# A fourth slot in the ring of weight blocks, two slots fewer in the ring of gathered expert rows

## The chip, the cores and the metric

The kernel runs on one NeuronCore of a Trainium2 chip. The metric is the device time of one execution in microseconds, as the median over runs. All data is float32.

## What is computed

One layer of a hybrid encoder over 1024 tokens of width 1024, followed by a mixture of single-neuron experts (PEER) and a gated embedding. Cut to what matters here:

```python
u = rmsnorm(h, mix_norm)
proj = u @ w_in                       # 1024 x 4880, cut into three head groups
y_a = mixer_a(...)                    # sliding-window attention, 8 heads
y_b = mixer_b(...)                    # Mamba-2: conv over x/B/C (1536 columns), chunked scan, gate z
y_c = mixer_c(...)                    # chunked attention with a learned distance bias
h = h + concatenate([y_a, y_b, y_c]) @ w_out        # 2048 x 1024
# PEER: for each token, 8 heads x 16 chosen experts of 16384
q = rmsnorm(h, ffn_norm) @ w_query                  # 1024 x 2048, scored against sub keys, top 16
ue, ve = take(expert_u, idx), take(expert_v, idx)   # 128 rows of 4 KB of each per token
h = h + einsum("te,ted->td", gelu(einsum("td,ted->te", u2, ue)) * gates, ve)
h = h + sigmoid(rmsnorm(h, ple_norm) @ w_gate) * (p @ w_proj)
```

The rows taken from `expert_u` and `expert_v` are 1024 x 128 x 4 KB of each, over 1 GB in all, and their indices are known only when a token's scores are there.

## The kernel before, in words

**Tiles and groups.** Tokens lie in 8 tiles of 128; a group is two tiles. The "front" of a group is everything up to the PEER scores: norm, projections by `w_in`, the three mixers, `w_out`, second norm, queries and scores. The front of group 0 runs first, alone. The fronts of groups 1 to 3 run beside the gathers of earlier tiles.

**Slots.** The PEER part is a sequence of 1024 slots (8 tiles x 128 chosen experts). In slot n GpSimd issues one indirect DMA that gathers, for the 128 tokens of a tile, one row each of `peer_u` (`gather_u`, L978), and 44 slots later one of `peer_v` (`gather_v`, L992). Each gather moves 128 rows of 4 KB. VectorE reduces a gathered u row set against the normalised tokens (`dot`, L1746); TensorE adds four v row sets at a time into PSUM with 8 matmuls (`values`, L2199).

**The rings.** The gathered u rows go into `u_ring` with RU = 8 slots, the v rows into `v_ring` with RV = 8. `gather_u(n)` waits until the dot 8 gathers back is done (`u_free`); `gather_v(n)` waits until the values step that read its slot is done (`v_free`, counted in steps of four). GpSimd issues u and v gathers alternately and in order, so a wait for one holds back the other. From u gather 720 on (GROW_U), when the last front is over, its space (the tensor `front`) serves as more slots: MORE_U = 4 and MORE_V = 8, so u has 12 slots and v 16.

**Weight blocks.** The projections read 1 MB blocks of weights through a ring of RW = 3 slots (`wr`), 35 blocks a group: 1 for the keys and values of mixer a, 8 for the other projections, 6 for the conv channels (`U_X`), 4 for z, 8 of `w_out`, 8 of `w_query`. SyncE issues the loads: after the step that ends block u it waits for that step and loads block u + RW (`load_block`, L728). Blocks are 512 rows x 512 columns, except the first and the six conv blocks, which are all 1024 rows x 256 columns and so have lines of 1 KB in DRAM. `x_project` (L2056) computes conv channels 128 at a time, 12 steps a group, with one block for two steps.

**Order.** Each engine runs the same list of steps, `whole_program`: the slots, with the steps of the fronts, of score selection and of the final gate placed between them by a table of costs (`PACE`). `begin` loads the first blocks and the small constants. At slot 708 SyncE comes to the step `g_load` (`gate_weights`), which loads the 4 MB of `ple_w_gate` and 1 MB of `ple_w_proj` over the space of the weight ring and what follows it; it waits for the last scores to be computed and to be stored in DRAM.

Of the kernel before, what the change touches and what calls it, by code (L numbers as in the profile page):

```python
# [12 lines left out]
P = 128  # L13
SEQ, D = 1024, 1024
TILES = SEQ // P
DCH = D // P
# [11 lines left out]
C_HEADS, C_WIDTH, C_BAND = 8, 512, 5  # L28
# [6 lines left out]
PH, PK, PKD, TOPK = 8, 128, 256, 16  # L35
KK = PH * TOPK

GT = 2
GROUPS = TILES // GT
NG = GT * P  # L40
RW, UNIT, WCH = 3, 512, 4
RU, RV, Q = 8, 8, 4
STEPS = P // Q

MORE_U, MORE_V = 4, 8
GROW_U, GROW_V = 720, 680
EDGE = 4
LAG = 12
# [5 lines left out]
LAST = TILES - 1  # L54
QUERY_UNITS = 4


LATER = dict(PE=0, ACT=0, DVE=0, SP=0)

PROJECTED = ("aq", "ck", "cq", "cv")
U_AKV, U_P, U_X, U_Z, U_O, U_Q, UNITS = 0, 1, 9, 15, 19, 27, 35
# [120 lines left out]
def o_steps(g):  # L184
    return [("o", g, c, part) for c, part in o_order(g)]
# [245 lines left out]
class Trunk:  # L431


    def __init__(self, nc, ctx, io):
        self.nc, self.ctx = nc, ctx
        sb = lambda name, shape, dt=F32: ctx.enter_context(nc.sbuf_tensor(name, shape, dt))
# [50 lines left out]
        self.c_sum = sb("c_sum", [P, GT, C_HEADS])  # L487


        self.front = sb("front", [P, 28176])  # L490
        cut = lambda at, n: self.front[:, at:at + n]
        self.wr = cut(0, 6144).rearrange("p (r c n) -> p r c n", r=RW, n=UNIT)
        self.wr_tall = cut(0, 6144).rearrange("p (r c n) -> p r c n", r=RW, n=2 * P)
        self.uT = cut(6144, 2048).rearrange("p (c n) -> p c n", n=NG)
        self.seg = cut(6144, 2048).rearrange("p (h l) -> p h l", l=P)
        self.yT = cut(8192, 4096).rearrange("p (c n) -> p c n", n=NG)
        self.kT_c = cut(12288, 3072).rearrange("p (a t n) -> p a t n", a=4, n=P)
        self.v_c = cut(15360, 3072).rearrange("p (t n) -> p t n", n=C_WIDTH)
        in_yT = lambda at, n: cut(8192 + at, n)
        arena = lambda at, n: cut(18432 + at, n)  # L500

        self.x_in = in_yT(2048, 2048).rearrange("p (b n) -> p b n", n=D)
        self.a_logits = in_yT(0, 1024).rearrange("p (b s n) -> p b s n", b=2, s=2)
# [30 lines left out]
        self.gain_row = arena(5120, 1024)  # L534
        self.h = arena(6144, 2048).rearrange("p (t n) -> p t n", n=D)

        self.sub = cut(12288, 2048).rearrange("p (h d) -> p h d", d=P)
        self.sub_T = cut(15360, 2048).rearrange("p (h k) -> p h k", k=PK)
        self.head_row = in_yT(0, REL_SIZE)[0:C_HEADS]
        self.ext = in_yT(320, C_NEAR + P)[0:C_HEADS]  # L540
        self.neg = in_yT(1216, 512)
# [8 lines left out]
        self.p_T = cut(19712, PLE).rearrange("p (c n) -> p c n", n=P)  # L550


        self.v_more = cut(19968, MORE_V * D).rearrange("p (b n) -> p b n", n=D)
        self.u_more = [cut(10240 + b * D, D) for b in range(MORE_U)]


        self.u_ring = sb("u_ring", [P, RU, D])
# [39 lines left out]
        w_in, w_out, w_query = io["w_in"][0], io["w_out"][0], io["peer_w_query"][0]  # L597
        z0, x0, c0 = A_QKV, A_QKV + B_WIDTH, A_QKV + B_IN
        rows = WCH * P
        parts = lambda w, at: [w[half * rows:(half + 1) * rows, at:at + UNIT].rearrange("(c p) n -> p c n", p=P) for half in range(2)]  # L600
        self.akv_src = w_in[:, A_WIDTH:A_QKV].rearrange("(c p) n -> p c n", p=P)
        self.blocks = [self.akv_src]
        for at in [0, c0 + C_WIDTH, c0, c0 + 2 * C_WIDTH]:
            self.blocks += parts(w_in, at)
        for j in range(6):
            self.blocks.append(w_in[:, x0 + 2 * P * j:x0 + 2 * P * (j + 1)].rearrange("(c p) n -> p c n", p=P))
        for j in range(2):
            self.blocks += parts(w_in, z0 + UNIT * j)

        self.o_chunks = [0, 12, 4, 8]  # L610
        for c in range(2):
# [7 lines left out]
        for g in range(GROUPS):  # L619
            t = g * GT + GT - 1  # L620
            ends = ([("p", g, "akv", 1)] + [("p", g, unit, half) for unit in PROJECTED for half in range(2)]
                    + [("x", g, 2 * j + 1) for j in range(6)] + [("z", t, u) for u in range(2) for half in range(2)]
                    + o_steps(g) + [("p", g, f"q{u}", half) for u in range(QUERY_UNITS) for half in range(2)])
            for i, step in enumerate(ends):
                self.block_end.setdefault(step, []).append(g * UNITS + i)
# [50 lines left out]

        return self.seg_early[t].rearrange("p b (h l) -> p (b h) l", l=P) if t < GT else self.seg

    def block(self, u):

        i = u % UNITS
        return (self.wr_tall if i == U_AKV or U_X <= i < U_Z else self.wr)[:, u % RW]

    def block_src(self, u):

        g, i = divmod(u, UNITS)
        if U_O <= i < U_Q:
            c, part = o_order(g)[i - U_O]
            i = U_O + 4 * c + part
        return self.blocks[i]  # L690
# [14 lines left out]
def sync_program(nc, sp, k, io):  # L705
    x = io["x"][0]
# [4 lines left out]
    def filled(key):  # L711
        b = k.bank[key]
        sp.wait_ge(k.filled[b.place], b.n + 1)
# [5 lines left out]
    def load_block(u):  # L719
        if u >= RW:  # L720
            end = next(step for step, blocks in k.block_end.items() if u - RW in blocks)
            if end in k.half_no:
                sp.wait_ge(k.w_free, k.half_no[end] + 1)
            elif end[0] in ("p", "o"):
                filled((*end[:3], GT - 1))
            else:
                filled(end)
        sp.dma_start(k.block(u), k.block_src(u)).then_inc(k.w_in[u % RW], 16)  # L728

    def load_x(t):  # L730
        sp.dma_start(k.x_in[:, t % 2, :], rows(x, t)).then_inc(k.x_here[t % 2], 16)

    def column(dst, src, n, sem):
        sp.dma_start(dst, src.rearrange("(c p) -> p c", p=n), allow_slow_non_contiguous=True).then_inc(sem, 16)
# [4 lines left out]
    def begin():  # L739
        load_x(0)  # L740
        load_x(1)
        load_block(0)
        column(k.mix_gain[:], io["mix_norm"][0], P, k.mix_in)
        load_block(1)
        load_block(2)
        sp.dma_start(k.sub, io["peer_sub_keys"][0].rearrange("h s k d -> k (h s) d")).then_inc(k.sub_in, 16)
        sp.dma_start(k.head_row, io["c_rel_bias"][0]).then_inc(k.row_in, 16)
        for j, name in enumerate(["a_q_norm", "a_k_norm", "c_q_norm", "c_k_norm"]):
            for half in range(2):
                column(k.qk_gain[half * HD:(half + 1) * HD, j:j + 1], io[name][0], HD, k.gains_in)  # L750
        sp.dma_start(k.sink[:], io["a_sinks"][0].partition_broadcast(P)).then_inc(k.gains_in, 16)
        column(k.out_gain[:, 0:4], io["a_out_norm"][0], P, k.gains_in)
        column(k.out_gain[:, 4:12], io["b_out_norm"][0], P, k.gains_in)
        column(k.out_gain[:, 12:16], io["c_out_norm"][0], P, k.gains_in)
        column(k.ple_gain[:], io["ple_norm"][0], P, k.gains_in)
# [92 lines left out]
        sp.dma_start(k.tile_io[:], rows(k.un_all, t)).then_inc(k.un_here, 16)  # L848

    def gate_weights():  # L850
        for lt in range(GT):
            filled(("q_s", LAST - GT + 1 + lt, QUERY_UNITS - 1))
            sp.wait_ge(k.sc_out[lt], 16 * GROUPS * QUERY_UNITS)
        sp.dma_start(k.wg, io["ple_w_gate"][0].rearrange("(c p) n -> p c n", p=P)).then_inc(k.wg_in, 16)
        sp.dma_start(k.wp, io["ple_w_proj"][0].rearrange("(c p) n -> p c n", p=P)).then_inc(k.wg_in, 16)

# [10 lines left out]
    def store(t):  # L867
# [5 lines left out]
        for half in range(2):  # L873
            sp.wait_ge(k.g_done, t + 1 + half)
            sp.dma_start(rows(k.out, t)[:, half_of(half)], k.hg[:, t % 2, half_of(half)]).then_inc(k.stored, 16)

    begin()
    for step in whole_program(LATER["SP"]):
        kind, *at = step
# [10 lines left out]
        elif kind == "c_bias":  # L890
            g, i = at
# [3 lines left out]
        elif kind == "c_s":  # L895
            g, half, n = at
            i = half * 4 + n // GT
# [971 lines left out]
def tensor_program(nc, pe, k):  # L1869
    mm, turn = nc.tensor.matmul, nc.tensor.transpose  # L1870
# [3 lines left out]
    def open_(key):  # L1874

        b = k.bank[key]
        for place, count in b.waits:
            pe.wait_ge(k.copied[place], count)
        return again(key)
# [9 lines left out]
    def block(g, i):  # L1889
        u = g * UNITS + i  # L1890
        pe.wait_ge(k.w_in[u % RW], 16 * (u // RW + 1))
        return k.block(u)

    def cols(t):
        return slice(t % GT * P, (t % GT + 1) * P)
# [154 lines left out]
        last.then_inc(k.pv_done, 1)  # L2050

    def x_project(g, c):
        w = block(g, U_X + c // 2)
        ps, filled = open_(("x", g, c))
        for j in range(DCH):
            last = mm(ps[:, 0:NG], w[:, j, c % 2 * P:(c % 2 + 1) * P], k.uT[:, j, :], start=(j == 0), stop=(j == DCH - 1))  # L2056
        last.then_inc(filled, 1)

    def dt(g):
# [187 lines left out]
    for step in whole_program(LATER["PE"]):  # L2247
# [25 lines left out]
        elif kind == "c_v":  # L2273
            c_v(*at)
        elif kind == "x":
            x_project(*at)
        elif kind == "dt":
            dt(*at)
# [83 lines left out]
```

## Time and profile before

| | |
|---|---|
| median of 3 runs | 3605.48 us (3596.02 to 3606.29) |
| profiled execution | 3605.48 us, span 3603.7 us, mean granted clock 0.802 |
| TensorE matmuls busy | 2481.4 us, 69% of the span |
| VectorE busy | 2188.7 us, 61% |
| GpSimd busy | 1953.9 us, 54% |
| ScalarE busy | 831.9 us, 23% |
| DMA | 1309.61 MB, mean 363 GB/s |

The span is the time from the first to the last instruction that the profile shows. Busy times are sums over the span; GpSimd's is that of issuing gathers. The DMA share of a stretch is the mean busy share of the 16 DMA engines; overlapping packets can take it a little above 1.

### The profile page before, as it was taken

The numbers are of one execution on the slowest core, as the hardware profiler recorded it, in microseconds if no ns is written. First come the engines' busy times: TensorE is split into PE (matmuls) and PEld (weight loads), VectorE is DVE, ScalarE is ACT, GpSimd is POOL, SyncE is SP. The second block draws the span as 40 slices with busy tenths as digits, with TensorE's granted clock in tenths as the row PEclk, the third lists the DMA queues.
The fourth block names the chain that finished last, engine by engine and source line by source line (L and its number), as shares of the span: only waits on it lengthen the run. The fifth ranks groups of instructions, "written<-read, shape, count | busy, mean of one in ns | idle before, by whom it ended". The sixth has DMA issues, their size and how long they took to land.

```text
span 3603.7 us, 33993 instructions
## 1 busy us (share of the span) xinstructions
PE 2481.4 (69%) x10840; PEld 1191.9 (33%) x10840; DVE 2188.7 (61%) x5382; ACT 831.9 (23%) x2020; POOL 1953.9 (54%) x2064
## 2 busy tenths in 40 slices
PE   8999687858867667576777768667635544545657
PEld 5754354433333444322333444323211111111112
DVE  1345867674556866765556767765556657565740
ACT  2442333241132222411132222311111111011110
POOL 0001555554556656555656656655566666666663
PEclk9999798879988877788988877788857667667768
DMA  6437999889999999999999999999999999999996
GB/s 202 149 116 285 369 398 390 326 332 401 405 402 400 402 367 375 379 366 406 407 403 400 400 379 387 397 366 407 405 380 409 401 389 382 382 389 377 380 383 244
DMA packets 438791, 1309.61 MB, mean 363 GB/s; under 512 B 53704, under 2 KB 105040, under 8 KB 436952
## 3 DMA queue, kind: packets, MB, share of 16 engines
q0 software_dynamic: 294912, 1073.87, 76.6%
q1 hardware_dynamic: 143704, 233.57, 17.9%
q8 instruction: 89, 1.46, 0.2%
q14 instruction: 86, 0.70, 0.1%
HBM read 1281.38 MB, written 29.44 MB: 364 GB/s over the span
## 4 chain that ended last, share of the span: by engine, by line
PE 26%; DMA 20%; issue 16%; DVE 16%; POOL 12%; another core or an unknown queue 6%; ACT 3%; SPq 1%; POOLq 0%; DVEq 0%; ACTq 0%
DMA v_ring<-peer_v,idx_v 11%; DVE u_ring L1746 7%; PE ps L2199 6%; PE ps L1937 5%; POOL v_ring L992 5%; POOL u_ring L978 5%; DMA u_ring<-peer_u,idx_u 4%; PE ps L2132 3%; PE ps L2121 2%; DVE front L1746 1%; PE ps L2024 1%; PE ps L2056 1%; POOL front L992 1%; DMA front<-peer_u,idx_u 1%
## 5 line engine op out<-in xcount | busy, mean ns | idle before, releaser
L1746 DVE CUSTOM_DVE_ANT_0 u_ring<-u_ring,ps 128x1024 f32<-128x1024 f32 x920 | 1101.6, 1217 | 448.0 <-DMA u_ring<-peer_u,idx_u 310.1
L992 POOL DMA_INDIRECT v_ring<-peer_v,idx_v x848 | 805.2, 949 | 827.9 <-PE ps L2199 429.5
L978 POOL DMA_INDIRECT u_ring<-peer_u,idx_u x920 | 879.7, 956 | 650.8 <-DVE idx_u L1731 317.2
L2199 PE MATMUL ps<-v_ring,spread 128*32 128x512 f32 x3392 | 599.3, 806 | 483.8 <-DMA v_ring<-peer_v,idx_v 306.0
L1937 PE MATMUL ps<-front 128*128 128x512 f32 x1024 | 461.7, 607 | 3.5 <-ACT front L1245 2.1
L2199 PEld LDWEIGHTS ps<-v_ring,spread 128*32 128x32 f32 x3392 | 123.0, 132 | 784.7 <-issue 774.8
L2199 PE MATMUL ps<-front,spread 128*32 128x512 f32 x704 | 181.5, 835 | 189.8 <-issue 117.4
L1937 PEld LDWEIGHTS ps<-front 128*128 128x128 f32 x1024 | 195.3, 195 | 272.6 <-issue 270.3
L2132 PE MATMUL ps<-front 128*128 128x512 f32 x512 | 230.3, 606 | 5.2 <-DMA front<-w_out 4.7
L992 POOL DMA_INDIRECT front<-peer_v,idx_v x176 | 166.8, 948 | 102.6 <-remote 49.0
L2056 PE MATMUL ps<-front 128*128 128x256 f32 x768 | 187.2, 398 | 8.4 <-DVE a_max L1521 4.2
L2056 PEld LDWEIGHTS ps<-front 128*128 128x128 f32 x768 | 149.0, 200 | 62.5 <-issue 42.6
L2230 PE MATMUL ps<-front 128*128 128x512 f32 x256 | 132.8, 671 | 48.8 <-issue 41.1
L2132 PEld LDWEIGHTS ps<-front 128*128 128x128 f32 x512 | 97.9, 195 | 141.2 <-issue 135.5
L1746 DVE CUSTOM_DVE_ANT_0 front<-front,ps 128x1024 f32<-128x1024 f32 x104 | 124.3, 1217 | 28.8 <-DMA front<-peer_u,idx_u 18.2
L1555 DVE CUSTOM_DVE_ANT_0 front<-ps,front 128x640 f32<-128x640 f32 (+2 forms) x64 | 42.1, 658 | 155.5 <-PE ps L2024 83.8
L2199 PEld LDWEIGHTS ps<-front,spread 128*32 128x32 f32 x704 | 34.3, 133 | 305.2 <-issue 304.6
L2121 PE MATMUL ps<-front 128*128 128x512 f32 x256 | 119.8, 623 | 0.0
L978 POOL DMA_INDIRECT front<-peer_u,idx_u x104 | 97.9, 942 | 31.7 <-issue 30.2
L2024 PE MATMUL ps<-front 64*128 64x128 f32 x480 | 90.9, 347 | 26.8 <-issue 13.3
L2034 PE MATMUL ps<-ident,front 128*128 128x128 f32 x240 | 49.9, 341 | 71.7 <-ACT front L1135 41.4
L2024 PEld LDWEIGHTS ps<-front 64*128 64x128 f32 x480 | 78.3, 246 | 54.1 <-issue 48.1
(254 smaller groups left out, 3035.3 us busy)
## 6 DMA issues: line engine op xcount, KB each, us to landing
front<-w_in SPq DMA_DIRECT2D x76, 1024.0 KB
front<-w_out SPq DMA_DIRECT2D x32, 1024.0 KB
front<-peer_w_query SPq DMA_DIRECT2D x32, 1024.0 KB
u_ring<-peer_u,idx_u POOLq DMA_INDIRECT x920
v_ring<-peer_v,idx_v POOLq DMA_INDIRECT x848
front<-x SPq DMA_DIRECT2D x16, 512.0 KB
scores<-front SPq DMA_DIRECT2D x32, 256.0 KB
s_in<-scores SPq DMA_DIRECT2D x64, 128.0 KB
```

The source lines that it names most:

```text
L978: nc.gpsimd.indirect_dma_start(row, None, io["peer_u"][0], bass.IndirectOffsetOnAxis(ap=k.idx_u[:, t % 2, j:j + 1], axis=0)).then_inc(here ...
L992: nc.gpsimd.indirect_dma_start(row, None, io["peer_v"][0], bass.IndirectOffsetOnAxis(ap=k.idx_v[:, m % 2, column:column + 1], axis=0)).the ...
L1555: nc.vector.tensor_tensor_reduce(out=k.c_logits[:, o % 2, 0:n], in0=ps[:, 0:n], in1=k.c_bias[:, i % 2, C_KEYS - n:], scale=1.0, scalar=NEG ...
L1746: nc.vector.tensor_tensor_reduce(out=row, in0=row, in1=k.un_ps, scale=1.0, scalar=0.0, op0=ALU.mult, op1=ALU.add, accum_out=k.dots[:, t % ...
L1937: last = mm(ps, k.uT[:, half * WCH + c, cols(t)], w[:, c, :], start=(half == 0 and c == 0), stop=(half == 1 and c == WCH - 1))
L2024: last = mm(ps[:, n * P:(n + 1) * P], k.qT_c[side, i // 2, cols(t)], k.kT_c[side, i // 2, kt % 6, :], start=True, stop=True)
L2034: last = turn(ps[:, j * P:(j + 1) * P], k.c_logits[:, (first + n) % 2, at:at + P], ident)
L2056: last = mm(ps[:, 0:NG], w[:, j, c % 2 * P:(c % 2 + 1) * P], k.uT[:, j, :], start=(j == 0), stop=(j == DCH - 1))
L2121: last = mm(ps, k.uT[:, c, cols(t)], w[c // WCH][:, c % WCH, :], start=(c == 0), stop=(c == DCH - 1))
L2132: last = mm(ps, k.yT[:, k.o_chunks[part] + j, cols(t)], w[:, j, :], start=(part == 0 and j == 0), stop=(part == 3 and j == WCH - 1))
L2199: last = mm(k.acc_ps[32 * j:32 * j + 32, half * 512:(half + 1) * 512], centres[:, at:at + 32], row[:, half * 512:(half + 1) * 512], start= ...
L2230: last = mm(ps[:, half * 512:(half + 1) * 512], k.fT[:, c, :], k.wg[:, c, half * 512:(half + 1) * 512], start=(c == 0), stop=(c == DCH - 1))
```

## The change

The ring of weights gets a fourth slot (RW = 4), and the u ring loses two (RU = 6); `front` grows by the 2048 floats a partition by which `u_ring` shrinks, and all that lies in `front` behind the weights moves by 2048. In the last part MORE_U is 5, so u has 11 slots instead of 12. The six conv blocks of 1024 rows x 256 columns become six of 512 x 512, like the others; `x_project` now needs two blocks for four channel steps and both are freed after the fourth. `begin` loads block 3 ahead of the remaining constants. `gate_weights` waits for the last query projection alone, since the gate weights now cover only the ring and the transposed tokens.

```diff
-RW, UNIT, WCH = 3, 512, 4
-RU, RV, Q = 8, 8, 4
+RW, UNIT, WCH = 4, 512, 4
+RU, RV, Q = 6, 8, 4
-MORE_U, MORE_V = 4, 8
+MORE_U, MORE_V = 5, 8
-        self.front = sb("front", [P, 28176])
+        self.front = sb("front", [P, 30224])
-        self.wr = cut(0, 6144).rearrange("p (r c n) -> p r c n", r=RW, n=UNIT)
-        self.wr_tall = cut(0, 6144).rearrange("p (r c n) -> p r c n", r=RW, n=2 * P)
-        self.uT = cut(6144, 2048).rearrange("p (c n) -> p c n", n=NG)
+        self.wr = cut(0, 8192).rearrange("p (r c n) -> p r c n", r=RW, n=UNIT)
+        self.wr_akv = cut(0, 8192).rearrange("p (r c n) -> p r c n", r=RW, n=2 * P)
+        self.uT = cut(8192, 2048).rearrange("p (c n) -> p c n", n=NG)
...
-        self.u_more = [cut(10240 + b * D, D) for b in range(MORE_U)]
+        self.u_more = [cut(10240 + b * D, D) for b in range(4)] + [cut(20480 + MORE_V * D, D)]
...
-        for at in [0, c0 + C_WIDTH, c0, c0 + 2 * C_WIDTH]:
+        for at in [0, c0 + C_WIDTH, c0, c0 + 2 * C_WIDTH] + [x0 + UNIT * j for j in range(3)] + [z0 + UNIT * j for j in range(2)]:
             self.blocks += parts(w_in, at)
-        for j in range(6):
-            self.blocks.append(w_in[:, x0 + 2 * P * j:x0 + 2 * P * (j + 1)].rearrange("(c p) n -> p c n", p=P))
-        for j in range(2):
-            self.blocks += parts(w_in, z0 + UNIT * j)
-                    + [("x", g, 2 * j + 1) for j in range(6)] + [("z", t, u) for u in range(2) for half in range(2)]
+                    + [("x", g, 4 * j + 3) for j in range(3) for half in range(2)] + [("z", t, u) for u in range(2) for half in range(2)]
...
+        load_block(3)
         sp.dma_start(k.sink[:], io["a_sinks"][0].partition_broadcast(P)).then_inc(k.gains_in, 16)
     def gate_weights():
-        for lt in range(GT):
-            filled(("q_s", LAST - GT + 1 + lt, QUERY_UNITS - 1))
-            sp.wait_ge(k.sc_out[lt], 16 * GROUPS * QUERY_UNITS)
+        filled(("p", GROUPS - 1, f"q{QUERY_UNITS - 1}", GT - 1))
     def x_project(g, c):
-        w = block(g, U_X + c // 2)
+        w = [block(g, U_X + c // 4 * 2 + half) for half in range(2)]
         ps, filled = open_(("x", g, c))
         for j in range(DCH):
-            last = mm(ps[:, 0:NG], w[:, j, c % 2 * P:(c % 2 + 1) * P], k.uT[:, j, :], start=(j == 0), stop=(j == DCH - 1))
+            last = mm(ps[:, 0:NG], w[j // WCH][:, j % WCH, c % 4 * P:(c % 4 + 1) * P], k.uT[:, j, :], start=(j == 0), stop=(j == DCH - 1))
```

## Rows read from the trace of the kernel before

**Rows 1.** The page: busy times, DMA queues, gathers and dots.

```profile
PE 2481.4 (69%) x10840; PEld 1191.9 (33%) x10840; DVE 2188.7 (61%) x5382; ACT 831.9 (23%) x2020; POOL 1953.9 (54%) x2064
...
q0 software_dynamic: 294912, 1073.87, 76.6%
...
L1746 DVE CUSTOM_DVE_ANT_0 u_ring<-u_ring,ps 128x1024 f32<-128x1024 f32 x920 | 1101.6, 1217 | 448.0 <-DMA u_ring<-peer_u,idx_u 310.1
```

**Rows 2.** Windows: stretch, sum, then busy by engine, PEclk, DMA share, GB/s.

```profile
330.00:420.00 90.00, 58.97 (x204) 33.52 (x203) 86.50 (x224) 26.87 (x68) 48.66 (x52) 0.81 0.98 367
...
750.00:810.00 60.00, 36.73 (x179) 21.19 (x179) 53.07 (x109) 23.10 (x52) 31.23 (x33) 0.73 0.82 298
810.00:1500.00 690.00, 509.14 (x2387) 262.22 (x2386) 434.69 (x1091) 172.59 (x422) 395.69 (x418) 0.83 1.01 393
1500.00:1560.00 60.00, 33.09 (x172) 18.37 (x175) 54.97 (x114) 18.79 (x41) 34.99 (x35) 0.70 0.90 337
...
2310.00:2370.00 60.00, 33.78 (x177) 17.11 (x177) 58.55 (x123) 19.60 (x43) 37.42 (x37) 0.70 0.97 366
...
2640.00:3570.00 930.00, 485.00 (x1912) 139.99 (x1912) 539.00 (x1278) 117.90 (x280) 618.01 (x650) 0.70 1.00 388
```

**Rows 3.** Waits of GpSimd, 320 to 2640 us: total, times, longest.

```profile
POOL v_ring L992 <- PE ps L2199: 426.6, 101, 13.4
...
POOL u_ring L978 <- DVE dots L1746: 75.4, 89, 6.4
```

**Rows 4.** Timeline of GpSimd at 1494 us: gathers in order.

```profile
1494.38 0.94 POOL L978 DMA_INDIRECT u_ring<-peer_u,idx_u  x1 [0.30 <-issue]
1495.62 1.14 POOL L992 DMA_INDIRECT v_ring<-peer_v,idx_v  x1 [0.31 <-issue]
1497.07 0.94 POOL L978 DMA_INDIRECT u_ring<-peer_u,idx_u  x1 [0.30 <-issue]
1498.31 1.63 POOL L992 DMA_INDIRECT v_ring<-peer_v,idx_v  x1 [0.30 <-issue]
1505.54 0.94 POOL L978 DMA_INDIRECT u_ring<-peer_u,idx_u  x1 [5.59 <-DVE dots L1746]
```

**Rows 5.** Timeline of VectorE in the same place.

```profile
1494.54 0.69 DVE L1718 TENSOR_TENSOR hot<-pair_f,steps 128x512 f32<-128x512 f32 x1
...
1503.43 0.69 DVE L1639 TENSOR_TENSOR front<-front,to_end 128x512 f32<-128x512 f32 x1
1504.04 1.21 DVE L1746 CUSTOM_DVE_ANT_0 u_ring<-u_ring,ps 128x1024 f32<-128x1024 f32 x1
```

**Rows 6.** Waits of GpSimd, 1480 to 1565 us.

```profile
POOL u_ring L978 <- DVE dots L1746: 11.9, 5, 5.6
```

**Rows 7.** Waits of GpSimd, 2660 us to the end.

```profile
POOL v_ring L992 <- remote: 66.4, 17, 6.8
...
POOL u_ring L978 <- DVE dots L1746: 3.1, 10, 0.3
```

**Rows 8.** Timeline of SyncE's queue, first constants and blocks 3 and 4.

```profile
18.73 1.24 SPq L734 DMA_DIRECT2D qk_gain<-c_k_norm  x2
...
30.64 0.98 SPq L728 DMA_DIRECT2D front<-w_in  x2
```

**Rows 9.** Waits of TensorE's weight loads, 0 to 320 us.

```profile
PEld ps L1937 <- DMA front<-w_in: 1.9, 1, 1.9
```

**Rows 10.** Timeline of TensorE, second group's output projection.

```profile
832.33 9.34 PE L2132 MATMUL ps<-front 128*128 128x512 f32 x16 [4.74 <-DMA front<-w_out]
```

**Rows 11.** Windows with other weights, and with the conv blocks, loading.

```profile
840.00:990.00 150.00, 123.75 (x472) 53.62 (x470) 84.06 (x197) 25.40 (x53) 75.79 (x80) 0.91 1.03 405
1110.00:1260.00 150.00, 104.86 (x588) 61.51 (x590) 110.47 (x300) 38.97 (x121) 93.56 (x100) 0.83 1.03 400
```

**Rows 12.** Timeline of SyncE's queue around the gate weights.

```profile
2580.08 39.82 SPq L815 DMA_DIRECT2D scores<-front  x4
2626.97 0.37 SPq L854 DMA_DIRECT2D front<-ple_w_gate  x1
```

More of the change, by code:

```diff
@@ L487, in __init__ @@
         self.c_sum = sb("c_sum", [P, GT, C_HEADS])
-        self.front = sb("front", [P, 28176])
+        self.front = sb("front", [P, 30224])
         cut = lambda at, n: self.front[:, at:at + n]
-        self.wr = cut(0, 6144).rearrange("p (r c n) -> p r c n", r=RW, n=UNIT)
-        self.wr_tall = cut(0, 6144).rearrange("p (r c n) -> p r c n", r=RW, n=2 * P)
-        self.uT = cut(6144, 2048).rearrange("p (c n) -> p c n", n=NG)
[L495 to L500, printed above, removed]
+        self.wr = cut(0, 8192).rearrange("p (r c n) -> p r c n", r=RW, n=UNIT)
+        self.wr_akv = cut(0, 8192).rearrange("p (r c n) -> p r c n", r=RW, n=2 * P)
+        self.uT = cut(8192, 2048).rearrange("p (c n) -> p c n", n=NG)
+        self.seg = cut(8192, 2048).rearrange("p (h l) -> p h l", l=P)
+        self.yT = cut(10240, 4096).rearrange("p (c n) -> p c n", n=NG)
+        self.kT_c = cut(14336, 3072).rearrange("p (a t n) -> p a t n", a=4, n=P)
+        self.v_c = cut(17408, 3072).rearrange("p (t n) -> p t n", n=C_WIDTH)
+        in_yT = lambda at, n: cut(10240 + at, n)
+        arena = lambda at, n: cut(20480 + at, n)
         self.x_in = in_yT(2048, 2048).rearrange("p (b n) -> p b n", n=D)
@@ L535, in __init__ @@
         self.h = arena(6144, 2048).rearrange("p (t n) -> p t n", n=D)
-        self.sub = cut(12288, 2048).rearrange("p (h d) -> p h d", d=P)
-        self.sub_T = cut(15360, 2048).rearrange("p (h k) -> p h k", k=PK)
+        self.sub = cut(14336, 2048).rearrange("p (h d) -> p h d", d=P)
+        self.sub_T = cut(17408, 2048).rearrange("p (h k) -> p h k", k=PK)
         self.head_row = in_yT(0, REL_SIZE)[0:C_HEADS]
@@ L550, in __init__ @@
         self.p_T = cut(19712, PLE).rearrange("p (c n) -> p c n", n=P)
-        self.v_more = cut(19968, MORE_V * D).rearrange("p (b n) -> p b n", n=D)
-        self.u_more = [cut(10240 + b * D, D) for b in range(MORE_U)]
+        self.v_more = cut(20480, MORE_V * D).rearrange("p (b n) -> p b n", n=D)
+        self.u_more = [cut(10240 + b * D, D) for b in range(4)] + [cut(20480 + MORE_V * D, D)]
         self.u_ring = sb("u_ring", [P, RU, D])
@@ L677, in seg_of @@
         return self.seg_early[t].rearrange("p b (h l) -> p (b h) l", l=P) if t < GT else self.seg
-    def block(self, u):
-        i = u % UNITS
-        return (self.wr_tall if i == U_AKV or U_X <= i < U_Z else self.wr)[:, u % RW]
     def block_src(self, u):
@@ L727, in load_block @@
                 filled(end)
-        sp.dma_start(k.block(u), k.block_src(u)).then_inc(k.w_in[u % RW], 16)
+        dst = k.wr_akv if u % UNITS == U_AKV else k.wr
+        sp.dma_start(dst[:, u % RW], k.block_src(u)).then_inc(k.w_in[u % RW], 16)
     def load_x(t):
@@ L1891, in block @@
         pe.wait_ge(k.w_in[u % RW], 16 * (u // RW + 1))
-        return k.block(u)
+        return (k.wr_akv if i == U_AKV else k.wr)[:, u % RW]
     def cols(t):
```

## The prediction

> **What bounds the kernel now.** I read the page first, for the busy times and the queues; then a table of windows, for which engine and how much DMA each stretch has; then GpSimd's waits, since it starts the gathers; then the timeline of one place where it stops; and last the waits of TensorE and of SyncE's queue, for the weights. The page alone misleads: TensorE is busy 69% of the span and VectorE 61% [rows 1], but from 330 us on the DMA engines are the bound. Over 810 to 1500 us their share is 1.01 at 393 GB/s, and over 840 to 990 us 1.03 at 405 GB/s, which I take as full rate [rows 2, 11]. The gathers are 1073.87 MB in 2048 pieces [rows 1], 0.524 MB each, so 1.30 us of full DMA each, and a slot (one u, one v) is 2.6 us.
>
> So a delay costs time only where it leaves the DMA engines without work, and work moved out of the full stretches gains. The DMA rate has its holes where VectorE is nearly full: 750 to 810 us (53.07 of 60 us busy, 298 GB/s), 1500 to 1560 us (54.97, 337 GB/s), 2310 to 2370 us (58.55, 366 GB/s), and 330 to 420 us (86.50 of 90, 367 GB/s) [rows 2]. These are the start of the gathers and the scans of three groups.
>
> How a hole is made is seen at 1494 us. VectorE runs front and selection work without a dot from 1494.54 to 1504.04 us [rows 5]. GpSimd issues gathers until 1498.31 us and then stands 5.59 us, to 1505.54 us, for the dot that began at 1504.04 us, because all 8 u slots are taken; the v gathers behind it in GpSimd's order stand too [rows 4].
>
> **The change part by part.**
>
> *Two u slots fewer, while the fronts run.* The gather at 1505.54 us waits for the dot 8 back. With 6 slots the gather two u gathers earlier, that of 1494.38 us, waits for the same dot. GpSimd then stands from there to 1505.5 us, and two u and two v gathers (1494.38, 1495.62, 1497.07, 1498.31 us) [rows 4] are issued after the stop and not before it. That is 4 x 1.30 = 5.2 us of DMA work which is not there to bridge it. Inside a stretch where VectorE is full, this doesn't add up from stop to stop: VectorE's own work sets how long the stretch lasts, a ring of 6 still feeds it, and the credit of the ring is lost once, at the end of which the gathers stand two slots further back. So I count 5.2 us once for each of the four full stretches: +20.8 us. From below: 0, if other waits of GpSimd lie over it.
>
> *The same outside these stretches.* GpSimd waits for dots 75.4 us in all before 2640 us, 89 times [rows 3], and 11.9 us of it around the 1500 us stretch [rows 6]. With four stretches of that size, 75.4 - 4 x 11.9 = 28 us of such waiting lie elsewhere, in short stops. With two slots fewer each begins earlier; what covers it is that GpSimd waits 426.6 us, 101 times, for TensorE to free v slots [rows 3], so that an earlier stop at u is mostly taken off the next stop at v, and that gathers already in flight keep the DMA engines busy. If the 28 us double with no cover, +28; if all is covered, 0. I take +8, nearer to the covered end, since the v waits are over five times the u waits. Next to be late behind a u stop are the v gathers and with them `values`.
>
> *11 slots for 12 after gather 720.* GpSimd waits for dots there 3.1 us in 10 waits of at most 0.3 us, which is its ordinary step, and really stops only for v, 66.4 us in 17 waits [rows 7]. The rate is 388 GB/s [rows 2]. One slot of 12 is not missed: 0; from above, one lost pair at the switch, +2.6.
>
> *The fourth weight slot.* Weights are hardly waited for. In the first 320 us, when TensorE is the bound, the one wait is 1.9 us [rows 9]. After that the clearest is 4.74 us at the second group's `w_out` [rows 10], where DMA is full anyway. With a fourth slot this wait goes, and the work after it stays bound by DMA: 0, and at most -4.7. But the ring is then filled one block further before the first gather, in a time when DMA has room: 1 MB less to move later, 1.05 MB at 405 GB/s: -2.6 us (from above 0).
>
> *Block 3 ahead of the constants.* It is issued now at 30.64 us, with block 4, behind the constants; the last gain column before its new place goes out at 18.73 us [rows 8]. It then is there well before TensorE needs it. The 1.9 us go, less the delay to the constants behind it: -1.1 us, between 0 and -1.9. This is on TensorE's path before the first gather, so it moves all that follows.
>
> *Conv blocks with lines of 2 KB.* While conv blocks load (1110 to 1260 us) full DMA gives 400 GB/s, while `w_out` and `w_query` load (840 to 990 us) 405 [rows 11]. If all of that is the 1 KB lines, it is 1.2% of 150 us = 1.9 us a group, 5.6 us for the three groups beside gathers; small score loads share the window, so I take 4: -4 us, between 0 and -5.6. The loads of group 0 don't lie on its path. That two blocks must be there for x step 0, and that they are freed in pairs, costs nothing: with four slots the next pair is loading during four steps.
> By the Trainium skill (DMA: Bandwidth & Descriptors, Specifications), lines of 512 B and more already reach line rate; by that rule the gain is 0 and the sum 4 us higher. The same page (Why small descriptors are slow) puts about 3 cycles on each packet on top of its beats of 32 B, 3 in 35 for 1 KB against 3 in 67 for 2 KB, an estimate of 4% of a 1 MB load, 0.1 us each and some 2 us for 18; the 400 against 405 GB/s leans to this one.
>
> *Gate weights without the wait for the stored scores.* They go out at 2626.97 us, while the last of four score stores was issued at 2619.9 (2580.08 + 39.82) [rows 12]. SyncE still passes that store first, in its order, so the load comes at most 7 us earlier. No work waits for it so soon. Some of it falls into a thin place in the DMA's work: -1 us, between 0 and -6.
>
> **Sum.** 20.8 + 8 + 0 - 2.6 - 1.1 - 4 - 1 = +20.1 us. Against the profiled execution's own 3605.48 us (span 3603.7 us and 1.8 around it), which is also the median of the runs, that is 3625.6; I say 3625 us.
>
> **The rivals.**
>
> *The short ring is covered (25%).* GpSimd's stops for v, 426.6 us, are much longer than those for u, and v's ring is the narrower one already, as it frees four slots at a time. If each earlier u stop only eats a v stop, no DMA work is lost: 3605.5 - 8.7 = 3597 us, no measurable change. Against it: at 1498 us the stop is for a dot, and no v stop follows at once [rows 4].
>
> *The weights were worth more than their waits show (13%); the other side.* SyncE serves everything in order, and TensorE's lateness is what GpSimd waits for most. If the wait of 4.74 us at `w_out` stands for one in each of three groups and these reach the v ring, and all gains are at their upper ends: -2.6 - 1.9 - 5.6 - 6 - 14 = -30, 3575 us with the u ring free of cost. It decides (faster by over 0.3%, 11 us) once u costs less than the gains by 11. Against it: only one such wait is in the trace.
>
> *Every stop counts (12%).* The short stops find no cover: 20.8 + 28 + 2.6 - some 5 of gains = +46, 3652 us. For it: GpSimd takes 1.24 us for a gather from issue to issue [rows 4] against 1.30 us of DMA, so that once the queue has run low it hardly fills again. Against it: the v waits, as above.
>
> **How the numbers follow.** The forecast has 50%, its own range 3613 to 3640. The range 3595 to 3655 takes in the covered case and nearly all of the last one, and leaves out the faster rival and both tails. A measurement of this kernel can tell about 0.3%, 11 us, from no change: above 3616 is slower, below 3595 faster. Slower: most of the 50, and the 12: 0.57. Same: the covered 25 and a little of the forecast's lower end: 0.28. Faster: the 13 and the covered case's tail: 0.15.
>
> **What would show it.** In the changed kernel's profile: GpSimd's wait for dots before the switch rises from 75.4 us to well over 100, and its wait for TensorE at v falls by a part of that. The four VectorE-full stretches have lower DMA rates (each about 5 us more of empty DMA). The windows with conv blocks come from 400 to about 404 GB/s. TensorE's wait for `w_in` before 320 us is gone, and that at `w_out` too. After the switch the waits stay as they are. The prediction is wrong if the DMA rate in the VectorE-full stretches holds although dots are waited for longer (covered), or if stops appear throughout 810 to 1500 us and that rate falls well under 393 GB/s.

## The result, and the profile after

The changed kernel takes 3666.45 us (median of 4 runs, 3660.18 to 3673.49) against 3605.89 us (3596.02 to 3609.82): ratio 1.0161, 95% interval [1.0133, 1.0188]. By the ratio it is slower by some 58 us (the medians are 60.6 us apart), and the time lies outside the range of 3595 to 3655 us. On a second chip the ratio was 1.0151 [1.0131, 1.0171]. The direction was forecast; the size was three times the +20 us that the sum gave.

The page after, the lines that answer to [rows 1]: TensorE, VectorE, ScalarE and GpSimd do as many instructions as before, in a longer span (3661.9 us), and the packets under 2 KB have gone from 105040 to 80464 with the conv blocks' new shape.

```profile
PE 2507.1 (68%) x10840; PEld 1198.9 (33%) x10840; DVE 2192.9 (60%) x5382; ACT 832.8 (23%) x2020; POOL 1955.5 (53%) x2064
...
DMA packets 426503, 1309.61 MB, mean 358 GB/s; under 512 B 53704, under 2 KB 80464, under 8 KB 424664
```

The same stretches of time as in [rows 2]; columns as there. The changed kernel reaches its work later (a load of the scan's decay rows in group 1 goes out at 725.82 us after 712.67, one in group 3 at 2363.39 after 2316.63), so from 750 us on a window doesn't hold quite the same work. VectorE is no fuller in them than it was, and the DMA rate has fallen also in the long stretches between: 393 to 387 GB/s over 810 to 1500 us, and there over 1110 to 1260 us, the window of [rows 11] with the conv blocks, 400 to 369, where the forecast had 404. Only after 2640 us it is nearly as before (385 for 388).

```profile
330.00:420.00 90.00, 58.41 (x203) 33.17 (x202) 85.48 (x222) 29.29 (x71) 46.80 (x49) 0.81 0.96 353
...
750.00:810.00 60.00, 33.15 (x154) 18.87 (x154) 46.79 (x91) 21.72 (x49) 24.59 (x27) 0.67 0.74 282
810.00:1500.00 690.00, 518.78 (x2380) 268.12 (x2380) 430.90 (x1084) 172.39 (x421) 395.89 (x417) 0.82 1.00 387
```

GpSimd's waits before the switch (320 to 2700 us), to be read against [rows 3]: the wait for dots went from 75.4 to 262.5 us, +187 (up to 2700 us the kernel before has 75.7), and that for TensorE at v from 426.6 to 320.7, -106. What was not taken off again is +81 us of GpSimd standing.

```profile
POOL v_ring L982 <- PE ps L2189: 320.7, 84, 8.6
...
POOL u_ring L968 <- DVE dots L1736: 262.5, 144, 13.2
```

One line of VectorE's waits answers to nothing that I had looked at. The rows are those of before and of after, for the loads of the distance bias that `c_s`, the attention of mixer c, adds to its scores:

```profile
DVE front L1555 <- DMA front<-c_bias_all: 18.3, 4, 6.0
```

```profile
DVE front L1545 <- DMA front<-c_bias_all: 35.0, 3, 12.1
```

After, it is one wait of 11 to 12 us in each of groups 1 to 3; before, it was two of about 3 us in group 1 and one of 6 us in each of the others. On the chain that ended last the bias loads of these three places stand with 18 to 20 us each in the kernel after. In the one before the chain passes only the last of the places by its bias, with less.

```profile
595.64 19.76 DMA front<-c_bias_all
...
2135.18 18.09 DMA front<-c_bias_all
```

```profile
2097.30 12.97 DMA front<-c_bias_all
```

The first of these places, in the timeline of the kernel after. SyncE's queue first: two blocks of weights, freed together by the last conv step, go out at 594.62 us and the bias loads right behind them.

```profile
594.62 0.92 SPq L719 DMA_DIRECT2D front<-w_in  x2
595.64 31.41 SPq L728 DMA_DIRECT2D front<-c_bias_all  x4
```

VectorE starts on its last gathered row at 602.66 us and then stands 11.32 us for the bias. The dots behind it in its order stand too.

```profile
602.66 1.22 DVE L1736 CUSTOM_DVE_ANT_0 u_ring<-u_ring,ps 128x1024 f32<-128x1024 f32 x1
...
615.56 0.56 DVE L1545 CUSTOM_DVE_ANT_0 front<-ps,front 128x384 f32<-128x384 f32 x1 [11.32 <-DMA front<-c_bias_all]
```

In the kernel before, at the same place, the last two weight blocks went out one by one, at 576.86 us and 12 us later, so that one of them stood close ahead of the bias. The bias was read 13.8 us after its issue, where the changed kernel needs 19.9.

```profile
589.68 25.27 SPq L737 DMA_DIRECT2D front<-c_bias_all  x4
```

```profile
603.46 0.56 DVE L1555 CUSTOM_DVE_ANT_0 front<-ps,front 128x384 f32<-128x384 f32 x1 [3.53 <-DMA front<-c_bias_all]
```

GpSimd in the changed kernel, with 6 rows of credit, issues a last gather at 606.45 us and then stands until the next dot, and the DMA rate falls from 401 GB/s over 600 to 610 us to 277 GB/s (the last two columns are DMA share and GB/s).

```profile
618.58 0.94 POOL L968 DMA_INDIRECT u_ring<-peer_u,idx_u  x1 [11.19 <-DVE dots L1736]
```

```profile
610.00:620.00 10.00, 1.93 (x8) 1.60 (x9) 4.23 (x16) 2.12 (x5) 1.12 (x2) 0.50 0.73 277
```

### The profile page after: what moved, and what is told of

The parts are those of the page before. It is cut to its first block, busy times and chain, and to the rows that moved or that the text cites. A ratio compares the mean times of both kernels' runs of the same rounds, so it can differ in the third digit from the quotient of the medians.

```text
span 3661.9 us, 33991 instructions
## 1 busy us (share of the span) xinstructions
PE 2507.1 (68%) x10840; PEld 1198.9 (33%) x10840; DVE 2192.9 (60%) x5382; ACT 832.8 (23%) x2020; POOL 1955.5 (53%) x2064
## 2 busy tenths in 40 slices
DMA packets 426503, 1309.61 MB, mean 358 GB/s; under 512 B 53704, under 2 KB 80464, under 8 KB 424664
## 3 DMA queue, kind: packets, MB, share of 16 engines
q0 software_dynamic: 294912, 1073.87, 75.7%
## 4 chain that ended last, share of the span: by engine, by line
PE 32%; DMA 19%; issue 15%; POOL 13%; DVE 12%; another core or an unknown queue 6%; ACT 3%; SPq 0%; POOLq 0%; DVEq 0%; ACTq 0%
DMA v_ring<-peer_v,idx_v 11%; PE ps L2189 9%; PE ps L1927 6%; POOL v_ring L982 5%; DVE u_ring L1736 5%; POOL u_ring L968 5%; DMA u_ring<-peer_u,idx_u 3%; PE ps L2122 3%; PE ps L2046 3%; PE ps L2220 2%; PE ps L2111 2%; PE ps L2014 2%; DMA front<-c_bias_all 2%; POOL front L982 1%
## 5 line engine op out<-in xcount | busy, mean ns | idle before, releaser
L1736 DVE CUSTOM_DVE_ANT_0 u_ring<-u_ring,ps 128x1024 f32<-128x1024 f32 x884 | 1060.7, 1218 | 482.3 <-DMA u_ring<-peer_u,idx_u 373.7
L968 POOL DMA_INDIRECT u_ring<-peer_u,idx_u x884 | 847.6, 959 | 814.9 <-DVE idx_u L1721 315.6
L2189 PE MATMUL ps<-v_ring,spread 128*32 128x512 f32 x3392 | 628.8, 827 | 546.1 <-DMA v_ring<-peer_v,idx_v 406.3
L1736 DVE CUSTOM_DVE_ANT_0 front<-front,ps 128x1024 f32<-128x1024 f32 x140 | 167.8, 1218 | 61.9 <-DMA front<-peer_u,idx_u 34.4
L968 POOL DMA_INDIRECT front<-peer_u,idx_u x140 | 132.4, 946 | 42.7 <-issue 40.9
L2024 PE MATMUL ps<-ident,front 128*128 128x128 f32 x240 | 50.3, 344 | 75.7 <-ACT front L1125 59.9
```

The source lines that it names most:

```text
L968: nc.gpsimd.indirect_dma_start(row, None, io["peer_u"][0], bass.IndirectOffsetOnAxis(ap=k.idx_u[:, t % 2, j:j + 1], axis=0)).then_inc(here ...
L1736: nc.vector.tensor_tensor_reduce(out=row, in0=row, in1=k.un_ps, scale=1.0, scalar=0.0, op0=ALU.mult, op1=ALU.add, accum_out=k.dots[:, t % ...
L2024: last = turn(ps[:, j * P:(j + 1) * P], k.c_logits[:, (first + n) % 2, at:at + P], ident)
L2189: last = mm(k.acc_ps[32 * j:32 * j + 32, half * 512:(half + 1) * 512], centres[:, at:at + 32], row[:, half * 512:(half + 1) * 512], start= ...
```

## The experiments

Ratios are to the kernel before on the same chip; the three sets ran on chips on which the kernel before took 3608, 3625 and 3613 us, so ratios are compared and not times. One per cent is 36 us.

### First set: how deep the u ring must be, and the conv blocks alone

The first three are the kernel before with its memory as it is, where GpSimd only waits earlier; slots are handed out in order of their last use.

```diff
-        if n >= GROW_U + MORE_U:
-            pool.wait_ge(k.u_free, n - RU - MORE_U + 1)
-        elif RU <= n < GROW_U:
-            pool.wait_ge(k.u_free, n - RU + 1)
+        if n >= room(n):                      # 6, 7 or 5 before gather 720, 12 after it
+            pool.wait_ge(k.u_free, n - room(n) + 1)
```

**6 rows.** 

> The kernel before with one change: u gathers keep 6 rows in flight or unread instead of 8 until gather 720, 12 after it; weights, blocks and layout as before. Theory A, the short u ring alone is the loss and its stops count nearly everywhere: 3655 to 3675 us, GpSimd's waits for dots before the switch 230 to 290 us. Theory B, my forecast's price of the ring is right (+21 to +29) and the rest comes from the weight side (paired conv blocks, loads in bursts of 2 MB): 3625 to 3635 us.

Measured: 1.0088 [1.0057, 1.0120], some +32 us, and waits for dots of 247.3 us before the switch. The wait is as theory A had it; the time lies between both theories, nearer to B. The ring alone is about half of what the change lost.

```profile
POOL v_ring L1009 <- PE ps L2216: 314.1, 84, 10.0
POOL u_ring L995 <- DVE dots L1763: 247.3, 159, 11.6
```

**7 rows.** 

> The same with 7 rows. Theory A: if each row of credit is worth the same, half of the loss of 6 rows, 3630 to 3640 us; if the loss grows with depth as ever more stops reach empty DMA queues, under half, 3615 to 3628 us. Theory B: +10 to +14, 3616 to 3620 us.

Measured: 1.0020 [1.0004, 1.0037], +7 us; waits for dots 142.8 us. Theory B and the growing form of A both allow this.

**5 rows.** 

> The same with 5 rows. Theory A, growing: the third row costs more than the first two each, over 3700 us, and waits for dots over 400 us. Theory B, once for each of the four full stretches: 3606 + 3 x 10 to 14, 3636 to 3648 us.

Measured: 1.0279 [1.0211, 1.0346], some +100 us; waits for dots 474.3 us. The first row taken away costs 7 us, the second 25, the third 69, with intervals of 1 to 13, 21 to 43 and 76 to 125 us for one, two and three rows together. The loss grows with each row, as A has it, and is not the same for each, as the once-a-stretch reading of B would make it.

**The conv blocks alone, with rings of 3 and 8.** The diff is that of the change for `blocks`, `block_end` and `x_project`, without the fourth slot.

> The kernel before with its rings of 3 and 8, and the conv blocks alone changed: six blocks of 512 x 512 used and freed in pairs, so with lines of 2 KB. Theory A: the DMA engines save what the forecast says or less, 3600 to 3606 us. Theory B: bursts of two blocks delay gathers, 3615 to 3635 us. With three slots a pair leaves one block ahead, so a wait of TensorE for w_in may show at the fifth and ninth conv step.

Measured: 1.0120 [1.0069, 1.0171], +43 us. That is neither my forecast's -4 nor A, and more than B's 3635 us at most: the paired blocks do harm. The run mixes two things, though. The first gather starts 19 us later (at 341 us, before 322), which the changed kernel with four slots has not (321 us). A pair leaves one block ahead in a ring of three, and TensorE stands 4.24 and 3.44 us ahead of the fifth and the ninth conv step of group 0, where such a wait was expected. The profile names no releaser for these two stops, so that they are for the weights is an inference. And VectorE waits for the bias just as in the changed kernel, with the u ring at its full 8:

```profile
DVE front L1551 <- DMA front<-c_bias_all: 35.3, 3, 11.9
```

### Second set: where the two halves lie

**Single conv blocks in the changed kernel.** Four slots, u ring of 6, and the conv blocks of before:

```diff
-                    + [("x", g, 4 * j + 3) for j in range(3) for half in range(2)] + ...
+                    + [("x", g, 2 * j + 1) for j in range(6)] + ...
-        w = [block(g, U_X + c // 4 * 2 + half) for half in range(2)]
+        w = block(g, U_X + c // 2)
```

> The changed kernel with its four weight slots and u ring of 6, but with the six conv blocks of 1024 x 256 of before, used and freed one by one. Theory C, the pairing of the conv blocks costs some 20 us beside the ring: 3635 to 3645 us, as the kernel before with 6 rows gave (3643), less what the fourth slot gives. Theory A, the pairing is free and what the changed kernel loses over that run is chance or the four slots: 3655 to 3670 us.

Measured: 1.0078 [1.0058, 1.0097]; VectorE's wait for the bias 11.4 us. Against 1.0151 and 1.0161 for the changed kernel, the new shape of the conv blocks costs 0.73 to 0.83%, 26 to 30 us by the middle values of runs on different chips. Against 1.0088 for 6 rows alone, what is left of the change (fourth slot, block 3 early, gate weights early) gives 0.1%, within the intervals of the two runs.

**The bias ahead of the weights.** The changed kernel, where the two blocks that the last conv pair frees are loaded after the first two bias loads:

```diff
-                    + [("x", g, 4 * j + 3) for j in range(3) for half in range(2)] + ...
+                    + [("x", g, 4 * j + 3) for j in range(2) for half in range(2)] + [("c_bias", g, 1)] * 2 + ...
+            elif end[0] == "c_bias":
+                filled(("x", end[1], XCH - 1))
```

> The changed kernel, where only the two weight blocks that follow the last pair of conv blocks are issued after the first two loads of the distance bias and not ahead of them. Theory C1, the pair's cost is these 2 MB ahead of the bias, for which VectorE waited 35.0 us in the changed kernel and 18.3 before: 3640 to 3650 us, that wait under 15 us. Theory C2, the pair costs elsewhere in the conv stage (steps at their weights, bursts that delay gathers): 3658 to 3670 us.

Measured: 1.0050 [1.0021, 1.0079]; it gives back 1.0 to 1.1 of the 1.5 to 1.6% and is, by its middle value, also ahead of the run with single blocks. VectorE waits for the bias once, 3.8 us. The edit does two things at once: the bias loads stand ahead of 2 MB in the queue, and SyncE no longer waits for the last conv step before it comes to them. Its queue shows the second: bias at 590.36 us, weights only at 618.38 us, where the changed kernel has 594.62 and 595.64 the other way round. (The 28 us between them are not the edit's alone: at this place the last conv step, for which the weights wait, ends that late.) The first two conv pairs and the lines of 2 KB are still there, so it is not these that cost. Which of the two effects of the edit gives how much is not separated.

```profile
590.36 0.81 SPq L730 DMA_DIRECT2D front<-c_bias_all  x2
618.38 0.94 SPq L721 DMA_DIRECT2D front<-w_in  x2
```

**6 rows only where VectorE is nearly full, and only elsewhere.** The kernel before with `room(n)` of 6 in the gathers 0 to 47, 144 to 167, 366 to 391 and 618 to 643 and 8 elsewhere, and the reverse.

> The kernel before with 6 rows for u only in the gathers of the four stretches in which VectorE is nearly full (gathers 0 to 47, 144 to 167, 366 to 391, 618 to 643), 8 elsewhere. My forecast's step: +21 us, 3625 to 3630 us, nearly all of the loss of 6 rows. Rival, stops outside carry it: +5 to +15, 3611 to 3621 us.

Measured: 1.0043 [1.0027, 1.0060], some +16 us, 10 to 22 by the interval.

> The complement: 6 rows everywhere before gather 720 but in those four stretches. My forecast's step: +8 us, 3612 to 3618 us. Rival: +20 to +30, 3626 to 3638 us.

Measured: 1.0041 [1.0023, 1.0059], some +15 us, 8 to 21 by the interval. The two together are 0.84%, near the 0.88% of 6 rows everywhere; by their middle values each holds half. My step had 21 and 8, both at the edge of these intervals.

### Third set: what stands ahead of the bias

**The changed kernel again.** 

> The changed kernel itself once more, so that it stands on one chip with the next three. Expected ratio to the kernel before 1.013 to 1.019, as first measured.

Measured: 1.0151 [1.0131, 1.0171]. VectorE's wait for the bias is 25.7 us in this trace, where the first trace of the same kernel had 35.0, at the same ratio; so the size of this wait in one trace can't be turned into us of the kernel's time.

**Single conv blocks, the last two refilled together.** The run with single blocks above, with one edit:

```diff
-                    + [("x", g, 2 * j + 1) for j in range(6)] + ...
+                    + [("x", g, 2 * j + 1) for j in range(4)] + [("x", g, 11)] * 2 + ...
```

> The changed kernel with single conv blocks of 1024 x 256 again (as the run of single blocks with four slots, ratio 1.0078), where only the refill of the fifth conv block is held back and issued together with that of the sixth, so that 2 MB stand ahead of the bias loads. Theory C1, what costs is these 2 MB ahead of the bias, not the pairing in the arithmetic: the loss comes back without any paired block, ratio 1.012 to 1.018, VectorE's wait for the bias 30 us or more. Theory C2, the cost lies in the paired blocks themselves: ratio stays at 1.006 to 1.010.

Measured: 1.0138 [1.0117, 1.0158]. No block is paired in the arithmetic, the lines are of 1 KB again, and 0.6% come back, most of what the conv blocks' new shape had cost, with the wait for the bias (29.6 us; theory C1 had 30 or more). The rows are that wait and SyncE's queue; before the edit the first block had gone out 12 us ahead of the bias.

```profile
DVE front L1549 <- DMA front<-c_bias_all: 29.6, 3, 11.1
```

```profile
592.73 0.92 SPq L723 DMA_DIRECT2D front<-w_in  x2
593.75 31.48 SPq L732 DMA_DIRECT2D front<-c_bias_all  x4
```

**The kernel before, with the bias first.** One block instead of two is moved behind the bias, and SyncE comes to the bias without waiting for the last conv step:

```diff
-                    + [("x", g, 2 * j + 1) for j in range(6)] + ...
+                    + [("x", g, 2 * j + 1) for j in range(5)] + [("c_bias", g, 1)] + ...
```

> The kernel before, rings of 3 and 8, where the refill that follows the last conv block is issued after the first two bias loads. If a megabyte ahead of the bias costs as C1 has it, the 18.3 us wait for the bias falls to under 6 and the time falls by 5 to 20 us, ratio 0.994 to 0.999. If one block was hidden already and only two are not: 1.000 within 0.2%.

Measured: 0.9969 [0.9956, 0.9982], some 11 us faster; one wait for the bias of 2.7 us is left. As above, the two effects of the edit are not separated.

**And the decay rows of the scan first.** In groups 1 to 3 the two `w_out` blocks that follow z are loaded after the first load of the decay rows:

```diff
-        ... + [("z", t, u) for u in range(2) for half in range(2)]
+        ... + [("z", t, 0)] * 2 + [("b_seg", g * GT) if g else ("z", t, 1)] * 2
+            elif end[0] == "b_seg":
+                filled(("z", end[1] + GT - 1, 1))
```

> The last one, and in groups 1 to 3 also the two w_out blocks that follow z are issued after the first load of the scan's decay rows, which took 21.4 us on the chain that ended last in the kernel before. If the same holds there: another 5 to 15 us, ratio 0.990 to 0.997. If that load is hidden, no more than the last run; if the w_out blocks come late by it, slower than the last run.

Measured: 0.9944 [0.9924, 0.9963], some 20 us faster than the kernel before, and the best of all kernels here. The intervals of the last two runs overlap, so that the second move adds to the first is likely and not shown by the times. Each of these decay-row loads fills 1 MB of SBUF, so here it is not a small load that goes first. On the chain that ended last, with the bias first alone, the second group's decay rows stand for 21.53 us; with both moves the longest piece of decay rows is 7.07 us. But ScalarE, which reads these rows, waits for them nearly as long: 42.2 us in 2 waits with both moves, 44.8 in 2 with the bias first alone. So how the second move would gain is not shown either.

```profile
709.82 21.53 DMA front<-cs_rows
```

```profile
1492.46 7.07 DMA front<-cs_rows
```

## Why the prediction was wrong, by its own steps

**The bound** was read rightly: before gather 720 the loss is in DMA rate, and it comes through GpSimd's stops.

**Two u slots fewer** were priced at 20.8 + 8 = 28.8 us, and 6 rows alone measured 0.88%, 32 us. The total holds, its working only in part, and the fit is partly luck: by their middle values the four stretches of full VectorE carry 16 us and not 21, the others 15 and not 8. In the others it was not the cover that was taken wrong. I had 20 of 28 us covered, 71%; in the run with 6 rows only there, waits for dots rose by 139 us (75.7 to 214.2, both up to 2700 us) while waits at v fell by 98 (426.6 to 329.1), 70%. What I had wrong is how much the stops grow: I let 28 us double, and they grew by five times that. Of the 41 us that GpSimd stands longer, 15 show in the time. (The 28 itself was high: the four stretches of [rows 2] hold 29.8, 7.6, 11.9 and 5.0 us of such waits, not 4 x 11.9, which leaves 21.)

**The step that failed** is the sentence on the conv blocks: "That two blocks must be there for x step 0, and that they are freed in pairs, costs nothing". I asked only whether TensorE would wait for the blocks. It hardly does with four slots; but a pair that is freed together is also loaded together, and SyncE issues all loads in one order. After the last conv step these 2 MB stand ahead of the bias, loads of 192 KB, that VectorE needs next. The conv blocks' new shape costs 26 to 30 us where I had -4: VectorE waits 35.0 us (25.7 in a second trace) instead of 11.4, in its order the dots wait behind it, and GpSimd behind those. That it is the 2 MB and not the pairing is shown by the run that holds back one refill of unpaired blocks (+0.6%), in whose trace TensorE waits for no block of weights. The last 0.1 to 0.2% between that run and the changed kernel is not settled; the intervals overlap. The forecast should have named what is queued behind these loads; it did so for GpSimd's queue and not for SyncE's.

**Lines of 2 KB** may still save something, but no run shows it: in the changed kernel the window of the conv blocks gave 369 GB/s, with the stops in it, and no run has the 2 KB lines without another change to the order of loads. The nearest pair, the changed kernel and the one with unpaired blocks of 1 KB lines and the last two refilled together, has the 2 KB lines at 1.0151 and the 1 KB lines at 1.0138: no saving, within the intervals. The Trainium skill's line rate from 512 B (DMA: Bandwidth & Descriptors, Specifications), by which the saving is none, is neither borne out nor refuted.

**Block 3 early** did what was said. It goes out at 20.30 us, TensorE's wait for `w_in` in the first 320 us is 0.2 us after the 1.9 of [rows 9], and the first gather starts 1.3 us earlier.

**The fourth slot, the gate weights, 11 slots for 12.** The wait for `w_out` of [rows 10] is gone; the gate weights go out with the last score store (2671.97 us, the store ending at 2671.93); the distance between the two kernels' gathers hardly changes after the switch (57 us at gather 736, 52 at the last), as said of 11 slots. Together with block 3 they were to give 4.7 us, and the two runs that tell them apart differ by 0.1%, 4 us, less than their intervals.

**The rivals.** "Every stop counts" came nearest in time (3652 us), and its mechanism is partly right: u stops outside the full stretches cost 15 us of the 28 that it gave them. But it didn't have the bias, and about half of the loss is there, so its nearness in time is luck in part. That the ring is covered, or that the weights are worth more, is refuted by the runs with 6 rows and with single blocks.

## What to carry to other kernels

When loads change their size or the moment at which they are issued, list what stands behind them in the same queue and who needs it first; a small load that a busy engine waits for goes ahead of large ones that are needed late. Here moving the bias forward made the kernel before 0.3% faster; with the decay rows moved as well it was 0.6%. A ring's depth is priced by the stops that it bridges, and each slot taken away costs more than the last (7, 25, 69 us here), so a ring is cut to fit only after one slot less has been measured. The waits that a ring has say little of those that a shorter one will have: here 75 us of waits for dots became 247 with two rows fewer, and a third of the growth was not taken off the engine's other waits.

## What I had not expected of the hardware

A load of 192 KB issued right behind 2 MB by SyncE, while gathers fill the DMA engines, kept its reader waiting until some 20 us after its issue (595.64 to 615.56 us in the changed kernel). With one block of 1 MB close ahead and the other 12 us earlier it was 13.8 us (589.68 to 603.46 us in the kernel before). For these loads the profile gives no time from issue to landing. For writes of 96 and 80 KB to `c_bias_all` between 108 and 118 us in the kernel before, ahead of the first gather, it gives medians of 2.7 and 2.8 us. So what is in flight and queued ahead of a small load sets its time here more than its own size; how that divides between the weight blocks and the gathers is not shown.
